# A final norm's product moved from VectorE to ScalarE and GpSimd for one token tile

**Profiler page.** One profiled execution on the slowest core, in us unless ns is written; L12 is line 12 of the kernel. 1 busy time (PEld: TensorE's weight loads), 2 busy tenths in 40 slices (PEclk: granted clock), 3 DMA queues, 4 the chain that ended last, 5 costly groups with the idle time before them and its releaser, 6 DMA issues.

```text
span 927.1 us, 13470 instructions
## 1 busy us (share of the span) xinstructions
PE 909.0 (98%) x4984; PEld 784.8 (85%) x4984; DVE 692.0 (75%) x942; ACT 445.2 (48%) x706; POOL 91.0 (10%) x119
## 2 busy tenths in 40 slices
PE   8999999999999999999999999999999999999995
PEld 6999999999999999999988888677777777777752
DVE  5648797777887877637831347799998989898977
ACT  6612311221211118842400334578787887878755
POOL 0000000020000000000000004321212121222110
PEclk9999999999999999999999999999999999999998
DMA  9020111111110311112421576699999999999978
GB/s 305 15 69 23 46 46 46 41 37 35 46 57 23 92 47 46 35 33 68 170 78 39 188 266 217 239 334 370 368 382 370 386 366 381 371 381 371 371 241 341
DMA packets 75146, 170.14 MB, mean 184 GB/s; under 512 B 11067, under 2 KB 48459, under 8 KB 62801
## 3 DMA queue, kind: packets, MB, share of 16 engines
q1 hardware_dynamic: 65873, 152.05, 46.3%
q0 software_dynamic: 9216, 17.32, 5.8%
HBM read 156.83 MB, written 22.47 MB: 193 GB/s over the span
## 4 chain that ended last, share of the span: by engine, by line
PE 91%; DVE 4%; DMA 2%; ACT 1%; issue 1%; SPq 0%; POOLq 0%; ACTq 0%; DVEq 0%
PE ps L1791 45%; PE ps L2077 16%; PE ps L1982 10%; PE ps L2054 9%; PE ps L2070 3%; PE ps L2031 2%; PE ps L1930 1%; PE ps L2039 1%; DVE x L1753 1%; PE ps L1920 1%; DMA xs<-in_x_prompt 1%; DVE hT L1171 1%; PE ps L1814 1%; PE ps L1869 1%; DMA yy<-YK 1%
## 5 line engine op out<-in xcount | busy, mean ns | idle before, releaser
L1791 PE MATMUL ps<-hT,w_hi 128*128 128x352 f32 x1344 | 328.6, 326 | 0.8 <-DVE hT L1171 0.8
L1791 PEld LDWEIGHTS ps<-hT,w_hi 128*128 128x128 f32 x1344 | 235.1, 188 | 1.9 <-DVE hT L1171 1.2
L1791 PE MATMUL ps<-hT,w_lo 128*128 128x352 f32 x672 | 218.0, 324 | 0.0
L1245 DVE SCALAR_TENSOR_TENSOR C<-V,w_dw,C 128x1086 f32<-128x1086 f32 x120 | 154.8, 1345 | 0.3
L1620 DVE TENSOR_TENSOR wgu_lo<-wgu,wgu_hi 128x1024 fp32r<-128x1024 f32 (+1 forms) x128 | 133.4, 1083 | 1.2 <-ACT wgu_hi L1056 1.1
L1791 PEld LDWEIGHTS ps<-hT,w_lo 128*128 128x128 f32 x672 | 125.9, 187 | 0.0
L1056 ACT ACTIVATE wgu_hi<-wgu 128x1024 fp32r<-128x1024 f32 x124 | 114.7, 956 | 7.1 <-PE ps L2077 3.7
L2077 PE MATMUL ps<-wgu_hi,XT_hi 128*104 128x512 f32 x224 | 100.1, 447 | 0.0
L1654 DVE TENSOR_TENSOR wdn_lo<-wdn,wdn_hi 128x1024 fp32r<-128x1024 f32 x62 | 73.7, 1230 | 25.8 <-ACT wdn_hi L1095 25.8
L1178 DVE TENSOR_TENSOR w_lo<-w_raw,w_hi 128x1024 fp32r<-128x1024 f32 (+1 forms) x44 | 45.2, 1028 | 57.7 <-ACT w_hi L851 57.7
L2077 PE MATMUL ps<-wgu_hi,XT_lo 128*104 128x512 f32 x224 | 88.3, 394 | 0.0
(11 more groups left out here) (278 smaller groups left out, 1473.7 us busy)
## 6 DMA issues: line engine op xcount, KB each, us to landing
wgu<-in_w_gate SPq DMA_DIRECT2D x32, 1024.0 KB, 13.5
wgu<-in_w_up SPq DMA_DIRECT2D x32, 1024.0 KB, 17.2
wdn<-in_w_down SPq DMA_DIRECT2D x32, 1024.0 KB, 17.3
w_raw<-in_w_in SPq DMA_DIRECT2D x28, 512.0 KB, 3.9
yy<-YK SPq DMA_DIRECT2D x16, 512.0 KB, 8.3
xs<-in_x_prompt SPq DMA_DIRECT2D x8, 512.0 KB, 7.5
wo_raw<-in_w_out SPq DMA_DIRECT2D x8, 512.0 KB, 5.1
xr<-in_x_prompt SPq DMA_DIRECT2D x16, 256.0 KB, 2.7
```

The lines of the kernel that those rows point to most:

```text
L1245: op = dve.scalar_tensor_tensor(out=C[:, g, :], in0=V[:, g, k:k + CWID], scalar=w_dw[:, g, k:k + 1], in1=C[:, g, :], op0=ALU.mult, op1=ALU ...
L1791: op = pe.matmul(ps[:, bank_of(m, c), 0:CH], a[s][:, k, :], r[:, k, c * CH:(c + 1) * CH], start=(k == 0 and q == 0), stop=(k == K - 1 and ...
```

**Timings so far.**

| what | value |
|---|---|
| median of 3 runs | 928.67 us (928.31 to 929.47) |
| profiled execution, its own time | 928.84 us |
| its span | 927.1 us |
| busy share of the span: TensorE, VectorE, ScalarE, GpSimd | 98%, 75%, 48%, 10% |
| last scatter of expert rows on the chain of waits ends | 899.84 us |
| VectorE busy in 905 to 910, 910 to 915, 915 to 920 us | 4.32, 4.74, 4.89 of 5 us |
| ScalarE busy in the same stretches | 3.18, 3.49, 4.33 of 5 us |
| GpSimd busy in the same stretches | 0 |
| last two stores asked for | 922.07 us, and 1.29 us on from there |

**Reference program.**

```python
# x: 1024 prompt rows and 32 sample rows of 1024 float32 each
x = x + y1 + y2                    # the token's two expert results, each scaled by its weight
y = x * rsqrt(mean(x * x) + 1e-6)  # by row
out = y * g_final                  # g_final: one row of 1024 values
```

**Modification.** Tile 1's product is no longer made by VectorE, which still takes the reciprocal. ScalarE multiplies the tile in place by the reciprocal, between its work for tile 3 and that for tile 5; GpSimd then multiplies by `g_final`. Tile 1's store waits for GpSimd and is asked for after those of tiles 3 and 5, not before them. Two semaphores that an earlier stage left at 16 count the two steps.

```diff
--- before.py
+++ after.py
@@ -389,6 +389,8 @@
         s_tact = sem("s_tact")
         s_xg = [sem(f"s_xg{u}") for u in range(4)]
         s_ys = [sem(f"s_ys{u}") for u in range(WB)]
+        s_scaled, SCALED = s_wo[0][0], 16
+        s_times_g, TIMES_G = s_wo[0][1], 16
         s_yy = [sem(f"s_yy{t}") for t in range(TILES)]
         s_yf = sem("s_yf")
 
@@ -529,6 +531,9 @@
         SECOND_ORDER = [8, 1, 3, 0, 5, 2, 4, 6, 7]
         LN_PIECES = [(a, min(LN_W, CWID - a)) for a in range(0, CWID, LN_W)]
         END = TAIL[-1]
+        BY_POOL = (1,)
+        STORES = [8, 3, 5, 1, 0, 2, 4, 6]
+        BY_DVE = [t for t in TAIL if t not in BY_POOL]
         ADDED = [t for t in TAIL[:-1] if t not in SUMMED]
         FIRST_ADDS = ADDED + [END]
         LEFT, RIGHT = slice(0, 512), slice(512, 1024)
@@ -624,10 +629,13 @@
                     sp.wait_ge(s_h2e, t - TILES + 3)
                 sp.dma_start(H2[t * P:t * P + n, :], h2[0:n, t % 2, :]).then_inc(s_h2st[t % 2], 16)
 
-            def store(i, t):
+            def store(t):
                 n = P if t < TILES - 1 else LAST
                 dst = O["y_prompt"][0, t * P:(t + 1) * P, :] if t < TILES - 1 else O["y_sample"][0]
-                sp.wait_ge(s_fo, i + 1)
+                if t in BY_POOL:
+                    sp.wait_ge(s_times_g, TIMES_G + BY_POOL.index(t) + 1)
+                else:
+                    sp.wait_ge(s_fo, BY_DVE.index(t) + 1)
                 sp.dma_start(dst, x1[0:n, t, :]).then_inc(s_out, 16)
 
             gate_v = I["w_gate"][0].rearrange("g e (p c) f -> (g e) p c f", p=P)
@@ -702,10 +710,10 @@
                 sp.wait_ge(s_ys[u], n_pass * (16 * (GE // WB)))
             for t in SECOND_ORDER:
                 rows_back(1, t, s_yy[t])
-            for i, t in enumerate(TAIL[:-1]):
-                store(i, t)
+            for t in STORES:
+                store(t)
             for h, cols in enumerate((LEFT, RIGHT)):
-                sp.wait_ge(s_fo, TILES + h)
+                sp.wait_ge(s_fo, len(BY_DVE) + h)
                 sp.dma_start(O["y_prompt"][0, END * P:(END + 1) * P, cols], x1[:, END, cols]).then_inc(s_out, 16)
             sp.wait_ge(s_out, 16 * (TILES + 1))
             sp.wait_ge(s_tail, 64)
@@ -835,6 +843,10 @@
             with pool.If(n > 1):
                 with pool.Fori(1, n) as p:
                     one(p)
+            pool.wait_ge(s_gfin, 16)
+            for i, t in enumerate(BY_POOL):
+                pool.wait_ge(s_scaled, SCALED + i + 1)
+                pool.tensor_tensor(x1[:, t, :], x1[:, t, :], g_fin_b[:], ALU.mult).then_inc(s_times_g, 1)
 
         @block.scalar
         def _(act):
@@ -1142,7 +1154,15 @@
                         act.activation(w_diag[:, q, k, :], ident[:], ACT.Copy, scale=wts[:, t, k:k + 1]).then_inc(s_wd, 1)
                 act.activation(end_diag[:], ident[:], ACT.Copy, scale=wts[:, END, 1:2]).then_inc(s_wd, 1)
                 act.activation(sumsq[:, 0:1], eps_rms[:], ACT.Sqrt)
+
+                def scaled(t):
+                    act.wait_ge(s_fr, TAIL.index(t) + 1)
+                    act.activation(x1[:, t, :], x1[:, t, :], ACT.Copy, scale=rstd[:, t:t + 1]).then_inc(s_scaled, 1)
+
                 for i, t in enumerate(TAIL[:-1]):
+                    if t == 5:
+                        for s in BY_POOL:
+                            scaled(s)
                     n = P if t < TILES - 1 else LAST
                     if t in SUMMED:
                         act.wait_ge(s_ps, SUMMED.index(t) + 1)
@@ -1749,6 +1769,8 @@
                 i, n = TAIL.index(t), rows_of(t)
                 dve.wait_ge(s_fs, i + 1)
                 dve.reciprocal(rstd[0:n, t:t + 1], rstd[0:n, t:t + 1]).then_inc(s_fr, 1)
+                if t in BY_POOL:
+                    return
                 dve.wait_ge(s_fr, i + 1)
                 dve.scalar_tensor_tensor(out=x1[0:n, t, :], in0=total(t, n), scalar=rstd[0:n, t:t + 1],
                                          in1=g_fin_b[0:n, :], op0=ALU.mult, op1=ALU.mult).then_inc(s_fo, 1)
@@ -2133,7 +2155,7 @@
                     expert_rows(t, 0)
                 for t in SUMMED:
                     expert_rows(t, 1).then_inc(s_ps, 1)
-                pe.wait_ge(s_fo, TAIL.index(0) + 1)
+                pe.wait_ge(s_fo, BY_DVE.index(0) + 1)
                 pe.wait_ge(s_f1, FIRST_ADDS.index(END) + 1)
                 pe.matmul(ps[:, 1, :], ident[:], x1[:, END, RIGHT], start=True, stop=False)
                 pe.wait_ge(s_yy[END], 16)
```

**Predicted.** At the end VectorE, ScalarE's chain behind TensorE's sums, and the DMA engines run nearly without a gap; 0.8 us sooner on VectorE less 0.2 to 0.3 us for stores leaves about 0.55 us: 928.67 becomes 928.1 us, range 927.0 to 929.6.

**After the run.** The edit hardly moved the run time (+0.15%).

The changed kernel takes 930.27 us (median of 20 runs, 928.53 to 934.16), the kernel before 928.88 us beside it (20 runs, 927.54 to 930.55). The ratio is 1.0015, with a 95% interval of 1.0009 to 1.0021: slower by about 1.4 us, where 0.55 us less was forecast.

A forecast was written before the change was run, and what follows sets the result against it.

The forecast's parts named there:

- tile 5's second add: On VectorE behind tile 1's removed product of 1.29 us: starts once its load lands, moving ScalarE's square up 0.5 to 1.2 us.
- GpSimd's product at about 2.6 us: Tile 1's new product on GpSimd: about 2.6 us, done near 912.9 us, before the store that stood ahead of it.
- the rival that the prediction named for a slower kernel: GpSimd and VectorE slow one another on shared data, product over 5 us, stores queue: near 930.7 us; chance 0.07.
- ScalarE's scaling: New scaling of tile 1 on ScalarE: about 1.06 us, falling into the 2.48 us idle stretch before tile 5's square.
- The later store: Last stores meet the same bytes in busy DMA engines and tile 1's is asked for later: 0.2 to 0.3 us lost.
- The gain of 0.55 us: At the kernel's end: VectorE's small add 0.8 us sooner, less 0.2 to 0.3 us at the stores, leaves about 0.55 us.

**Why the prediction was wrong.**

**The main cause.** GpSimd's product and a VectorE instruction with both tensor inputs in SBUF did not run side by side here: the later one waited for the earlier one to end. GpSimd's product, asked for at 910.41 us, met tile 5's add, which kept its 1.28 us and ended at 911.37; from there to its own end at 913.60 are 2.23 us, close to the 2.37 us that it took in a run where it was held back until VectorE read tiles in PSUM. VectorE's product of tile 3, asked for at 911.48, showed 3.19 us instead of 1.28, so 1.91 us went, and VectorE was on the path that sets the end. Shown by runs: with GpSimd's product left out the loss was gone (ratio to the kernel before 1.0001, 0.9992 to 1.0010); with nothing but such a product added to the kernel before, and nobody waiting for it, the loss was there (1.0012, 1.0003 to 1.0021), again with an instruction of 3.19 us. In the Trainium skill, the page "SBUF — State Buffer", section "Who interferes with whom", states that a VectorE instruction with two SBUF inputs contends with a GpSimd instruction that reads SBUF, that this contention is an exclusive lock in which the order of issue decides who waits, and that a VectorE instruction with at most one SBUF input does not contend, outside some fast modes that the page calls 2-port. The traces agree: 3.19 us beside it with two inputs in SBUF, 1.28 us with one of them in PSUM.

**The sum.** The prediction said that tile 5's second add, and with it ScalarE's square, would move up by 0.5 to 1.2 us, depending on when its load lands. That held, at the low end: 0.53 us in the trace of the changed kernel, counted from the end of the last scatter of expert rows. The load was the limit; VectorE idled 1.02 us for it. From there: 0.53 us gained and 1.91 lost would be 1.38 later; 0.24 us of small gaps ahead of tile 5's product in the kernel before were absorbed (the difference between 1.38 and the 1.14 us read from the trace), and 1.13 of that reached VectorE's small add of tile 7's sums near the end. The median time moved by 1.4 us; the trace, which is one execution, shows the sign and the rough size of that, not each tenth.

**The step that failed** is the one that booked GpSimd's product at about 2.6 us and asked only whether it is done before its store. It is a fair size for the product itself (2.37 us beside tiles in PSUM; 3.19 with its own wait of about 0.96 inside), but the sum had no term for what it takes from VectorE, the engine that it was to relieve: 1.91 us, more than the 1.29 us that were moved. A part of the mechanism did stand in the rival that the prediction named for a slower kernel, that GpSimd and VectorE slow one another, with 930.7 us as the time, near the 930.27 measured. That nearness is luck, for the way there was another: shared data, a product over 5 us and stores queueing behind it. GpSimd's product took 3.19 us, data read by both engines did no harm where VectorE took its other input from PSUM, and no store had to queue for the loss: VectorE lost the time directly. The forecast gave 0.87 to a change within 0.2%, and 0.15% is within it; but the time went up where 0.55 us less was forecast, and 930.27 us lies above the range of 927.0 to 929.6.

**ScalarE's scaling** fell into idle time, as forecast: it took 1.15 us, about 1.06 had been booked, and tile 5's square still found ScalarE idle.

**The later store.** The prediction let 0.2 to 0.3 us go to the stores. With the order of the stores changed alone the ratio was 0.9995 (0.9986 to 1.0004): no cost is shown, but one of that size isn't excluded. From the request for the last two stores to the end of the span the traces show 5.03 us in the kernel before and 4.54 to 5.40 us in the others, so how much of a shift on VectorE the last stores pass on stays open.

**The gain of 0.55 us**, 0.8 us sooner on VectorE less 0.2 to 0.3 for the stores, wasn't shown either. With the product left out (1.0001, 0.9992 to 1.0010), and with it held back beside tiles in PSUM (1.0006, 0.9997 to 1.0015), no difference from the kernel before is shown. Their traces have the small add 0.40 and 1.05 us sooner, counted from the scatter, but each follows an execution 0.8 to 0.9 us faster than the median of its kernel (927.88 against 928.68 us, 927.97 against 928.83). Both shifts are those of tile 5's add, which started as soon as its load was there. A gain of half a microsecond is too small for the first of these intervals and lies outside the second, so with the product left out it stays open, and with it held back the 0.55 us are excluded.

**What to carry to other kernels.**

Before work is moved from VectorE to GpSimd, look at what VectorE runs meanwhile: beside instructions with two tensors in SBUF, VectorE paid for the moved work after all, and more than it had been spared (1.91 us for a product that it makes in 1.28, since GpSimd needs 2.2 to 2.4 us). Beside instructions that take one tensor from PSUM it cost VectorE nothing, so the place in the order decides. And such a wait is not listed as idle time: compare the duration of one instruction with that of its equals.

The trace of the kernel before already held this sign, in an earlier stage where GpSimd multiplies beside VectorE instructions with both inputs in SBUF (rows of short windows, as a longer one prints equal neighbours as one row):

```profile
570.62 0.79 DVE L1537 TENSOR_TENSOR where<-slot_f,rank 128x624 bf16<-128x624 f32 x1
570.62 1.95 POOL L770 TENSOR_TENSOR h<-x,g_ffn_b 32x512 f32<-32x512 f32 x1 [0.32 <-DMA H<-h]
571.32 1.91 DVE L1537 TENSOR_TENSOR where<-slot_f,rank 128x624 bf16<-128x624 f32 x1
...
574.62 1.28 POOL L770 TENSOR_TENSOR h<-x,g_ffn_b 32x512 f32<-32x512 f32 x1 [2.04 <-DVE x L1564]
```

The first VectorE instruction took 0.79 us, its equal behind it 1.91; GpSimd's product between them took 1.95 us, its equal later 1.28. Such pairs can be looked for before work is moved.

**What the runs showed of the hardware.**

GpSimd's product of 128x1024 float32 took 2.37 us beside products of VectorE that read PSUM, and 3.19 and 3.23 us where it met a VectorE instruction with two inputs in SBUF first. The page "GPSIMD Engine Reference" of the Trainium skill, section 3.1, gives 4497 ns for a tensor-tensor add of 2048 elements; half of it, 2.25 us as an estimate, lies within about 0.1 us of what the traces show. In the changed kernel GpSimd came second to tile 5's add and was then ahead of VectorE's next product: between the two VectorE instructions stood a reciprocal on 128x1 of 0.16 us, as short as elsewhere, and by the ends of the three (911.37, 913.60 and 914.67 us) GpSimd went ahead in that gap.
